# RWKV stage: pair grams behind the gates, tokens turned during the substitution

**Profiler page.** How to read it: one execution, slowest core, us unless ns; L and a number is a source line. 1 busy time by engine, 2 the same in 40 slices (tenths; PEclk the granted TensorE clock), 3 DMA queues, 4 the chain that set the end, 5 groups by cost and what they waited for, 6 DMA issues and landing times. The chain is left out here.

```text
span 1348.0 us, 25174 instructions
## 1 busy us (share of the span) xinstructions
PE 1245.5 (92%) x11246; PEld 1203.6 (89%) x11246; DVE 805.7 (60%) x828; ACT 517.0 (38%) x582; POOL 56.1 (4%) x46
## 2 busy tenths in 40 slices
PE   6999999998999999969996688699999999999998
PEld 4999999977899999968886587699999999999997
DVE  3766533679676663359887863766673356675332
ACT  4433332533553432243662223244332344333322
POOL 0100000200010000000003100010000001000000
PEclk9999999999999999998998696799999999999998
DMA  6354544532245544453340000245544633544520
GB/s 220 109 177 156 175 169 157 167 109 74 68 151 159 179 162 157 167 167 98 125 142 3 11 2 4 67 144 162 174 157 158 206 125 102 184 156 162 177 99 35
DMA packets 99242, 175.83 MB, mean 130 GB/s; under 512 B 11616, under 2 KB 18808, under 8 KB 99150
## 3 DMA queue, kind: packets, MB, share of 16 engines
q1 hardware_dynamic: 98828, 174.35, 39.2%
q10 hardware_dynamic: 322, 0.10, 0.0%
HBM read 172.11 MB, written 2.33 MB: 129 GB/s over the span
## 5 line engine op out<-in xcount | busy, mean ns | idle before, releaser
L330 DVE TENSOR_TENSOR w_lo<-raw,w_hi 128x2048 fp32r<-128x2048 f32 (+1 forms) x104 | 237.2, 2282 | 280.8 <-ACT w_hi L316 280.6
L316 ACT ACTIVATE w_hi<-raw 128x2048 fp32r<-128x2048 f32 (+1 forms) x104 | 197.6, 1900 | 311.9 <-PE PS L347 310.8
L345 PE MATMUL PS<-mlp_x_hi,w_hi 128*128 128x288 f32 x1024 | 305.0, 298 | 4.9 <-PEq L1061 3.4
L345 PE MATMUL PS<-ff_hi,w_hi 128*128 128x288 f32 x1024 | 303.1, 296 | 0.0
L346 PE MATMUL PS<-ff_hi,w_lo 128*128 128x288 f32 x1024 | 302.1, 295 | 0.0
L346 PE MATMUL PS<-mlp_x_hi,w_lo 128*128 128x288 f32 x1024 | 302.1, 295 | 0.0
L347 PE MATMUL PS<-mlp_x_lo,w_hi 128*128 128x288 f32 x1024 | 301.1, 294 | 0.0
L347 PE MATMUL PS<-ff_lo,w_hi 128*128 128x288 f32 x1024 | 301.1, 294 | 0.0
L345 PEld LDWEIGHTS PS<-mlp_x_hi,w_hi 128*128 128x128 f32 x1024 | 191.9, 187 | 7.2 <-issue 3.8
L347 PEld LDWEIGHTS PS<-ff_lo,w_hi 128*128 128x128 f32 x1024 | 192.8, 188 | 0.0
L347 PEld LDWEIGHTS PS<-mlp_x_lo,w_hi 128*128 128x128 f32 x1024 | 192.8, 188 | 0.0
(11 more groups left out here) (462 smaller groups left out, 1423.3 us busy)
## 6 DMA issues: line engine op xcount, KB each, us to landing
raw<-in_w_up SPq DMA_DIRECT2D x64, 1024.0 KB, 5.3
raw<-in_w_down SPq DMA_DIRECT2D x64, 1024.0 KB, 5.0
raw<-in_attn_w_in SPq DMA_DIRECT2D x6, 1024.0 KB, 6.6
raw<-in_attn_w_out SPq DMA_DIRECT2D x4, 1024.0 KB, 5.0
raw<-in_rwkv_w_r SPq DMA_DIRECT2D x4, 1024.0 KB, 5.0
raw<-in_rwkv_w_k SPq DMA_DIRECT2D x4, 1024.0 KB, 5.0
raw<-in_rwkv_w_v SPq DMA_DIRECT2D x4, 1024.0 KB, 5.0
raw<-in_rwkv_w_o SPq DMA_DIRECT2D x4, 1024.0 KB, 5.0
```

Of the source, the lines that this page charges most:

```text
L316: nc.scalar.activation(w_hi[:, n % SPLITS, :, 0:width], raw[:, n % RAWS, :, 0:width], ACT.Copy) \
L330: nc.vector.tensor_tensor(w_lo[:, n % SPLITS, :, 0:width], raw[:, n % RAWS, :, 0:width], w_hi[:, n % SPLITS, :, 0:width].bitcast(F32), ALU ...
L345: nc.tensor.matmul(out, hi, rhs_hi(k), start=first and k == 0, stop=False)
```

**Starting point.**

- median of 3 runs: 1350.44 us (1348.99 to 1351.13)
- the profiled execution, its own time: 1349.79 us
- its span: 1348.0 us
- busy share PE / DVE / ACT / POOL: 92% / 60% / 38% / 4%
- mean granted TensorE clock: 0.962
- GpSimd's product of `k` with the inverse decay: from 705.69, 5.16 us
- GpSimd's `late_keys`: from 710.93, 6.27 us
- last product of the first block, `bonus`: from 724.83, 2.62 us for two
- TensorE's first pair gram: from 740.87

**Computes.**

```python
def rwkv7_mixer(h, shift_prev, wkv0, mix, w0, w1, w2, a0, a1, a2, g1, g2, k_k, k_a, r_k, w_r, w_k, w_v, w_o, lnx_g, lnx_b):
    ...   # r, decay, k, v, a, g from token-shifted projections; kk: normalised keys
    neg_kk, b = -kk, kk * a
    def step(state, inp):
        r_t, w_t, k_t, v_t, a_t, b_t = inp
        sa = jnp.einsum('bhvk,bhk->bhv', state, a_t)
        state = (state * w_t[:, :, None, :] + sa[..., None] * b_t[:, :, None, :]
                 + v_t[..., None] * k_t[:, :, None, :])
        return state, jnp.einsum('bhvk,bhk->bhv', state, r_t)
    wkv_t, ys = lax.scan(step, wkv0.astype(f32), seq)
    ...   # group norm of ys -> yn
    bonus = (jnp.sum(r * k * r_k, axis=-1, keepdims=True) * v).reshape(B, T, D)
    out = ((yn + bonus) * g) @ w_o
```

**Modification.** The token block is taken out. The pair grams move to the end of the first block, in two halves of the channels, each behind its half of the scaled keys; one of their two masks and half of the bonus sums stay there, the other half of each moves to the block after. GpSimd's two products go to VectorE. ScalarE's exponentials of the first block are reordered. In the last block TensorE turns the tokens (two PSUM buffers of two banks, all copied by ScalarE) between the doublings of the sample; `gram_out` comes between the last doublings; VectorE does the substitution in one piece and masks the grams of `gram_out` after it. The masks' loads move to the first block; GpSimd's memsets move into the last.

```diff
@@ first block @@
 @block.gpsimd
-                nc.gpsimd.tensor_tensor(k[:, :, :], k[:, :, :], shrunk[:, :, :], ALU.mult).then_inc(late_keys.sem, 1)
...
-                nc.gpsimd.tensor_tensor(t2[:, :, :].rearrange(seg, s=CH), k[:, :, :].rearrange(seg, s=CH), LAST_DECAY,
-                                        ALU.mult).then_inc(late_keys.sem, 1)
 @block.tensor
-                for q, b in enumerate((4, 0)):
-                    pe.wait_ge(gate_out.sem, gate_out.at(q + 1))
...
+                pe.wait_ge(gate_out.sem, gate_out.at(1))
+                head_sums(pe, 0)
+                pe.wait_ge(gate_out.sem, gate_out.at(2))
+                for q in range(2):
+                    pe.wait_ge(based_keys.sem, based_keys.at(q + 1))
+                    for ng in range(2):
+                        mm = gram_pair(ng, q)
+                        if q:
+                            mm.then_inc(gram_a.sem, 1)
 @block.vector
-                step(V.scalar_tensor_tensor(ar[:, 0, :, :], t1[:, :, :], -1.0, logw[:, :, :], ALU.mult, ALU.mult))
-                step(V.tensor_tensor(t1[:, :, :], t1[:, :, :], rate[:, :, :], ALU.mult))
...
+                for q in range(2):
+                    c4 = slice(4 * q, 4 * q + 4)
+                    step(V.scalar_tensor_tensor(ar[:, 0, c4, :], t1[:, c4, :], -1.0, logw[:, c4, :], ALU.mult, ALU.mult))
+                    step(V.tensor_tensor(t1[:, c4, :], t1[:, c4, :], rate[:, c4, :], ALU.mult))
+                    step(V.tensor_tensor(k[:, c4, :], k[:, c4, :], shrunk[:, c4, :], ALU.mult))
+                    V.tensor_tensor(bt[:, c4, :], t1[:, c4, :], shrunk[:, c4, :], ALU.mult).then_inc(based_keys.sem, 1)
...
+                for dst, keys in ((t2, k), (t1, bt)):
+                    step(V.tensor_tensor(dst[:, :, :].rearrange(seg, s=CH), keys[:, :, :].rearrange(seg, s=CH), LAST_DECAY,
+                                         ALU.mult))
...
+                scale_values(dve, 0)
+                gram_masks(dve, 0)
@@ token block: removed @@
@@ recurrence, TensorE @@
-            gram_pair(0)
-            gram_pair(1)
             pe.wait_ge(masked_a.sem, masked_a.at(1))
             gram_sample()
+            pe.wait_ge(bonus_made.sem, bonus_made.at(1))
+            head_sums(pe, 1)
+            pe.wait_ge(masked_a.sem, masked_a.at(2))
+            sample_tokens(0)
+            sample_tokens(1)
+            pe.wait_ge(bonus_made.sem, bonus_made.at(2))
+            for i in range(4):
+                tokens(i)
+            pe.wait_ge(masked_smp.sem, masked_smp.at(1))
+            pe.wait_ge(spread_ak.sem, spread_ak.at(1))
+            pe.wait_ge(tok_out.sem, tok_out.at(2))
+            doubling(0)
+            tokens(4)
+            tokens(5)
+            doubling(1)
+            tokens(6)
+            tokens(7)
+            doubling(2)
+            pe.wait_ge(tok_out.sem, tok_out.at(9))
             gram_out(0)
+            doubling(3)
+            pe.wait_ge(tok_out.sem, tok_out.at(10))
             gram_out(1)
-            pe.wait_ge(masked_smp.sem, masked_smp.at(1))
-            pe.wait_ge(spread_ak.sem, spread_ak.at(2))
-            for level in range(5):
-                doubling(level)
+            doubling(4)
             pe.wait_ge(x_copied.sem, x_copied.at(1))
+            pe.wait_ge(masked_bc.sem, masked_bc.at(1))
             pe.wait_ge(double_out.sem, double_out.at(5))
             apply(x_diag, b_tok, 0, applied)
@@ recurrence, ScalarE @@
+            sample_tokens_out(0)
+            sample_tokens_out(1)
...   # the twelve copies of power and ak_diag_s
+            for i in range(4):
+                tokens_out(i)
+            double(0)
+            tokens_out(4)
+            tokens_out(5)
+            double(1)
+            tokens_out(6)
+            tokens_out(7)
+            double(2)
...   # the four copies of ak_diag
+            double(3)
+            double(4)
@@ recurrence, VectorE @@
...   # second mask, transpose, sample's masks
-            substitute(inv, 8, 22)
+            scale_values(dve, 1)
+            substitute(inv, 1, CH - 1)
...   # x_diag; then the masks of gram_out
```

More of the change, by code:

```diff
@@ L245, in build @@
         "pool_z", "z_out_act", "z_out_dve", "pooled_pe", "pooled_x", "state_rows_pe", "state_rows_out",
-        "gate_pe", "gate_out", "late_keys", "based_keys", "inner_done", "inner_out", "lora_done", "lora_out", "proj_out")}
-    dve_own, act_own, pool_own = Own(nc, "dve_own"), Own(nc, "act_own"), Own(nc, "pool_own")
+        "gate_pe", "gate_out", "tok_pe", "tok_out", "based_keys", "inner_done", "inner_out", "lora_done", "lora_out", "proj_out")}
+    dve_own, pool_own = Own(nc, "dve_own"), Own(nc, "pool_own")
     def rows4(w, r0, c0, width=CW):
@@ L1791, in stage_rwkv @@
         (key_squares, key_sums, key_inverse, key_root, key_spread, key_scaled, modulated, summed, earlier, decays, chunk_decay,
-         receptance, bonus_parts, bonus_sums, bonus_made, gate_pe, late_keys, based_keys, load3) = (S[n] for n in (
+         receptance, bonus_parts, bonus_sums, bonus_made, gate_pe, based_keys, load3) = (S[n] for n in (
              "key_squares", "key_sums", "key_inverse", "key_root", "key_spread", "key_scaled", "modulated", "summed_decay",
              "earlier_decay", "decays", "chunk_decay", "receptance", "bonus_parts", "bonus_sums", "bonus_made", "gate_pe",
-             "late_keys", "based_keys", "stage_load"))
+             "based_keys", "stage_load"))
@@ L1796, in stage_rwkv @@
         lerp_a, lerp_w, lerp_g = (at("lerp_a", unit(2), ARC), at("lerp_w", unit(3), ARC), at("lerp_g", unit(9), ARC))
         LORA_ORDER, LORA_BANK = (4, 5, 6, 7, 1, 2, 3, 0), (4, 6, 4, 6, 4, 6, 0, 2)
+        GT = 4 * CH
+        PSLOTS, SSLOTS = SEQ // GT * HEADS16, HEADS16 // 4
+        small_at = unit(14)
+        v_tok, a_tok = at("v_tokens", hi_at, [P, PSLOTS, N]), at("a_tokens", hi_at + 8192, [P, PSLOTS, N])
+        k_tok = at("k_tokens", hi_at + 16384, [P, PSLOTS, KW])
+        b_tok = at("b_tokens", hi_at + 28672, [P, PSLOTS, KW])
@@ new lines, in stage_rwkv @@
+        gram = at("gram", hi_at + 40960, [P, 2, PSLOTS, CH])
+        inv = at("inverse", hi_at + 49152, [P, CH, CH])
+        product = [at(f"product{i}", hi_at + 53248 + 1024 * i, [P, 256]) for i in range(2)]
+        tail = Area(hi_at + 55296)
+        va_s = tail.take("va_sample", [P, 2, SSLOTS, N])
+        bk_s = tail.take("bk_sample", [P, 2, SSLOTS, KW])
+        gram_s = tail.take("gram_sample", [P, 2, SSLOTS, CH])
+        gram_t = tail.take("gram_turned", [P, SSLOTS, CH])
+        ak_diag_s = tail.take("ak_diag_sample", [P, SSLOTS, P])
@@ new lines, in stage_rwkv @@
+        power = [tail.take("power0", [P, 2, SSLOTS, P]), at("power1", unit(12) + 4096, [P, 2, SSLOTS, P])]
+        x_diag = at("x_diag", unit(10), [P, PSLOTS, P])
+        ak_diag = at("ak_diag", unit(6), [P, PSLOTS, P])
+        solved = at("solved", unit(4), [P, PSLOTS, KW])
+        state_rows = at("state_rows", unit(4) + 13824, [P, HEADS16, N])
+        carry = at("carry", hi_at + 28672, [P, 8, C, KW])
+        carry_s = at("carry_sample", hi_at + 55296 + 8704, [P, C, KW])
+        add = at("add", unit(10), [P, 8, C, N])
@@ new lines, in stage_rwkv @@
+        add_s = at("add_sample", hi_at + 55296 + 8704 + 3072, [P, C, N])
+        y = at("y", unit(6), ARC)
+        state_at = {n: unit(12) + 2048 * (n - 2) for n in range(2, 6)}
+        state_at.update({n: unit(7) + 2048 * (n - 6) for n in range(6, 9)})
+        state_at.update({"s0": unit(7) + 6144, "s1": unit(10) + 16384})
+        states = {n: at(f"state_{n}", a, [P, C, N]) for n, a in state_at.items()}
+        states[1] = add[:, 0, :, :]
+        state_out = at("state_out", unit(4), [P, 2, D])
@@ new lines, in stage_rwkv, with half_of, group, gram_pair @@
+        masks = at("masks", small_at, [P, 3, CH])
+        pair_eye = at("pair_eye", small_at + 384, [P, N])
+        head_mean = at("head_mean", small_at + 1152, [P, P])
+        ysq = at("y_squared", unit(13), ARC)
+        def half_of(i):
+            return slice(N * i, N * i + N)
+        def group(g):
+            return slice(CH * g, CH * g + CH)
+        gram_a, masked_a = S["gram_a"], S["masked_a"]
+        strict = masks[:, 0, :].unsqueeze(1).unsqueeze(1)
+        def gram_pair(ng, q):
+            for c in range(4 * q, 4 * q + 4):
+                for g in range(4):
+                    t = slice((4 * ng + g) * CH, (4 * ng + g + 1) * CH)
+                    for half in range(2):
+                        mm = nc.tensor.matmul(PS[group(g), 2 * ng + half, c * N:(c + 1) * N],
+                                              ar[half_of(half), 0, c, t], bk[half_of(half), :, c, t],
+                                              start=True, stop=True)
+            return mm
@@ new lines, in gram_masks, with head_sums @@
+        def gram_masks(dve, ng):
+            dve.wait_ge(gram_a.sem, gram_a.at(ng + 1))
+            nc.vector.tensor_tensor(gram[:, :, HEADS16 * ng:HEADS16 * (ng + 1), :],
```

(192 more changed lines are left out.)

19 lines of the change are left out of this document (3 added, 16 removed).

**Predicted.** TensorE's chain to the first apply was taken as the bound: its bill goes from 44 us to 55 us, but from 726, so applies start about 4 us earlier, at about 781. Forecast 1346 us, range 1339 to 1353.

**After the run.** Change in run time: -0.77%.

The changed kernel takes 1339.38 us (1339.1 to 1339.83, 4 runs) against 1349.72 us (1348.82 to 1351.13, 4 runs) for the kernel before: a ratio of 0.9923, 95% interval 0.9906 to 0.994. That is 10.3 us; 4.4 us had been forecast (1350.4 to 1346), and the time lies 0.4 us above the lower end of the stated range.

The account below looks back on a forecast made before the run.

Parts of the forecast that it names:

- TensorE's chain, and not VectorE's, ends last: Before the first apply: TensorE's chain, released by ScalarE's last doubled copy at 785.2, ends about 5 us after VectorE's diagonal copy.
- only adds slack: VectorE's substitution starts near 734 and its diagonal copy ends near 761, nearly 20 us earlier, without deciding the time.
- VectorE's chain of key products gains 2.5 us without GpSimd: VectorE's key products: 7.6 us given back without GpSimd, about 5.1 us paid for GpSimd's two products, some 2.5 gained.
- token turns, sample tokens and half the head sums add 14 us, with 2 us of waits,: Last block on TensorE: this work comes in at 14 us, plus some 2 us of waits as ScalarE alone copies.
- TensorE's bill, its work from the opening of the last block to the first apply, is 55 us from 726: Before, 44 us; 5 us of pair grams leave, 14 us and 2 us of waits come in; applies at about 781.
- hidden issue time and the lower clock at the first applies "cancel": Grams between doublings hide some issue time but lower the clock for last doubling and first applies; net effect taken as none.
- The feared low clock through most doublings: Strongest opposite case: clock 0.50 through most doublings and applies adds about 9 us, ending near 1355 us; slower overall 0.16.

**Why the prediction was right in direction and too small in size.**

The main cause of the measured 10.3 us is that TensorE reaches the first apply 16.6 us sooner after ScalarE's second gate copy, late in the first block (53.75 us instead of 70.38). By the starts of TensorE's rows, the pair grams give 5.2 of these, since they now lie under VectorE's key products; the grams towards the outputs give 6.6, the sample's grams 1.9, the doublings 2.8, and the rest of the first block 1.3, while the token turns with half of the head sums cost 1.2 more than the token block did. The grams towards the outputs now stand between dense doublings, at a clock of 1.00 instead of 0.50, and their issue stops fall from 7.9 us to 3.2. Of the 16.6 us, 2.7 are lost ahead of the gates, 2.5 in the first applies and 1.5 behind them.

Each part undone alone cost much of the gain: with the grams towards the outputs ahead of the doublings the kernel took 1345.05 us instead of 1339.38, with the pair grams back in the last block 1347.49, with the two products back on GpSimd 1343.64. The three add up to 18 us, more than the whole gain: they are not independent, since each also moves where TensorE's clock falls. With the grams in one row behind the token turns they still took 12.1 us, not the old 15.2, so their place between the doublings is worth 3.5 of the 6.6 us; the other 3.1 came already with the place behind dense turns. No run put the token block back alone.

- **That TensorE's chain, and not VectorE's, ends last** was right. Before and after, the first apply is released by ScalarE's last doubled copy. With the pair grams back in the last block, VectorE's diagonal copy ended 13 us ahead of the first apply. But VectorE sets when the last block opens: its first mask ends at 728.9 us, and TensorE's first gram there starts at 729.2, after 4.9 us of waiting.
- **That VectorE's lead "only adds slack"** was too short. The diagonal copy came at 762.3 as forecast (761), but TensorE was ready at 771.3, and a copy that ended at 779.8, as before, would have held the apply back by more than 8 us. So some 8 of the 17 us by which VectorE's chain ends sooner were needed for the gain; this is worked out from the two traces and was not run.
- **That VectorE's chain of key products gains 2.5 us without GpSimd** was somewhat high. From its first product to the bonus product it took 16.3 us instead of 17.9, a gain of 1.6. GpSimd's return cost the kernel 4.3 us, though: 2.15 directly, as VectorE's half-size products beside GpSimd still took 5.1 us and the last block opened later, and 2.9 more in longer issue stops and at the low clock before the first apply, while the gates came some 1.9 us sooner in that execution.
- **That token turns, sample tokens and half the head sums add 14 us, with 2 us of waits,** was near: they measured 14.3 us, 2.6 us of waiting included, against 16. By the traces, taking the token block away saved TensorE next to nothing, since the block had taken 13.1 us; this was not run.
- **That TensorE's bill, its work from the opening of the last block to the first apply, is 55 us from 726** is the step that failed. It measured 42.1 us, from 729.2. The mis-sized term is the work left in it: grams and doublings were carried over at their old durations. The grams towards the outputs fell from 15.2 to 8.6 us, the sample's grams from 4.2 to 2.3, the doublings from 19.8 to 17.0, 11.3 us in all. That the time still lies inside the stated range, by 0.4 us, is owed to what was lost elsewhere: 2.7 us ahead of the gates and 1.5 us at the end, neither of them foreseen.
- **That hidden issue time and the lower clock at the first applies "cancel"** failed with it. The clock did fall under the first applies (6.25 us instead of 3.78), which cost 2.5 us, but the other side was 6.6 us of grams towards the outputs and 2.8 of doublings. The feared low clock through most doublings did not come: it was granted at 1.00 from 738 to 768 us, under all but the last.
- **Not foreseen at all:** the new order of VectorE's work in the projections makes TensorE wait 2.26 us instead of 1.02 for the tenth weight chunk, and in this execution the clock then fell to half for some 3.5 us. The gates come 2.7 us later: 1.26 are there ahead of the stage, and 1.5 lie inside it (121.7 us to the second gate copy instead of 120.3). The wait alone did not cost them: in two kernels with the same wait and no fall it took 120.2 us. With the old order of these two operations put back, the wait was 1.1 us and the gate copy came 1.95 us sooner after the stage's start, but the time stayed (1339.74 us): longer issue stops and the low clock took it back later.

What stays open is how much of each single part is its own and how much is the clock: the kernels with the grams towards the outputs ahead of the doublings and with the pair grams back in the last block scatter over 5.1 and 6.5 us from run to run, with the mean granted clock going from 0.962 to 0.967 and from 0.961 to 0.971.

**What to carry to other kernels.**

Price long strings of small matmuls with their issue stops (here 1.9 us for every 128 in a row), then ask where the stops can be hidden: behind dense work of another kind, or behind a wait, 110 to 256 of them ran before a stop came. Price a stretch that is moved anew, at the clock and with the stops of its new place, and not at its old duration: the same 512 matmuls took 15.2 us in their old place, 12.1 behind dense turns and 8.6 between doublings. When the bill for one engine is cut, check the chain beside it, since the gain ends where that chain becomes the last.

**What the runs showed of the hardware.**

A VectorE product with both inputs in SBUF, beside a GpSimd product, ended somewhat less than its own time alone after GpSimd's had ended. Two products of 1152 elements per partition (1.36 us alone) took 5.14 and 5.11 us and ended 1.22 us after GpSimd's (713.40 against 712.18 and 718.55 against 717.33); two of 2304 elements (2.56 us alone) took 6.36 and 6.31 us in the kernel before and ended 2.41 us after GpSimd's (713.26 against 710.85 and 719.61 against 717.20). So a half product beside GpSimd costs far more than half of a whole one. The Trainium skill, "SBUF — State Buffer", section "SBUF: two separate sides", calls the port pair that VectorE and GpSimd share an exclusive lock, held for the whole instruction, with the other engine fully blocked, and counts in a VectorE operation with two inputs in SBUF against a GpSimd operation that reads SBUF; the traces here agree, with the numbers above.

Issue stops of TensorE come about every 128 small matmuls, 1.9 us each in the kernel before, where a matmul and its weight load are two instructions. The Trainium skill, "Runtime: NRT & Kernel Launch", section "Instruction fetch mechanics", says that instructions are fetched ahead in blocks of 256, and that the cost of crossing a block is mostly hidden. The spacing agrees, though no run shows that the stops are such crossings; if they are, the cost is hidden here only behind dense work or a wait (256 matmuls in 2.54 us), and in a string of small matmuls the measured stop decides.

The granted clock can fall behind the same wait in one kernel and not in another: after 2.26 us of waiting for a weight chunk it was 0.72 on average from 690 to 696 us in the changed kernel and in the one with the grams towards the outputs ahead of the doublings, and 1.00 in the kernels with the pair grams back in the last block and with two products back on GpSimd. A change that moves TensorE's work by a microsecond or two can so win or lose about 2 us elsewhere: the order that won 1.95 us up to the gates left the time at 1339.74 us against 1339.38.
